# Two more weight buffers in a hybrid decoder kernel, and its attention steps three k-steps later

## The chip, the cores and the metric

The kernel runs on the eight cores of one Trainium2 chip. Each core computes 64 of the 512 tokens and writes its own 64 rows; there is no collective. The metric is the device time in microseconds of the slowest core, as the median of several runs. The profile is of one execution, taken on the slowest core of that execution (core 5).

## The reference

One decoder layer on x (512 tokens, 2048 features), in float32:

```
u = rmsnorm(x) ; z = u @ w_in
y_rwkv = rwkv7_mixer(shifted z)      # 16 heads of 64: decay, rate and gate from small LoRA
                                     # products, keys normalised per head, a linear recurrence
                                     # over the tokens, group norm, a bonus sum(r*k*r_k)*v, gate
y_fox  = fox_mixer(fq, fk, fv, ff)   # 16 heads of 64: q, k rmsnorm per head,
                                     # softmax(q k^T / 8 + c_q - c_k, causal) @ v
h = x + concat(y_rwkv, y_fox) @ w_out
h = h + square(relu(rmsnorm(h) @ w_ff1)) @ w_ff2
h = h + sigmoid(rmsnorm(h) @ w_ple_gate) * (p @ w_ple_proj)
out = rmsnorm(h)
```

A core needs keys and values of all tokens up to its own, so every core computes them for a window of 512 tokens, and everything else for its 64 tokens alone.

## The kernel before, in words

**Start.** The projections that only the own tokens need (r, the output gate's features, fq) run on `w_first`, streamed in 16 pieces (L562 to L565). The table of constants `cst` and the first weight tiles follow on the same queue.

**The loop.** Thirty-four tiles of 128 columns of `w_in` (two small ones, then k, v, fk and fv for eight pairs of heads) are multiplied with the whole window. Each tile is split into a high and a low part (ACT L958, POOL L1510), and TensorE does three matmuls for each of 16 k-tiles: L833, L834 and L835. These three together are a k-step, or hook. After hook n every engine calls its share of the side work due at n. There are 544 hooks in the loop, and some more behind it. Each engine executes its list in order, and semaphores join the lists. The hook numbers come from tables at the head of the file: `FEATURES` (where a pair's features begin), `ALGEBRA` (twelve steps of chunked recurrence algebra for each pair), `SCAN_AT` (the recurrence itself) and `FOX` (where the attention of a pair begins). `meets` (L84) pushes an attention start on until its use of PSUM banks 4 and 5 doesn't coincide with others. The starts are 112, 176, 273, 336, 400, 464, 496 and 536.

**One attention step** (`fox(i, n)` on each engine, n counted from the start) is: square of fk on ACT (n = 0), sums on PE (4, L765), mean, root and reciprocals (DVE L1369, ACT L1057, DVE L1373 in three parts), kh on DVE (10, L1376), logits on PE (13, L769 and L770), mask and maximum on DVE (14 and 15, L1381 to L1385), exponential and scaling on ACT (17 and 19, L1060, L1063), v turned on PE (18, L775) and copied (20, L1066), probabilities turned (23, L781) and copied (24, L1069), heads on PE (27, L788), copied out on ACT (28, L1073).

**Recurrence algebra.** Two lines of it matter here: the state input on PE (step 11, weights `vt`, `wm`) needs wm from DVE (L1342, step 10), and the state step on PE (step 10) needs `ym` from DVE (L1339) and `vt` from ACT (L1047), both of step 9. All small products have the source line L573.

**The tail.** After the loop come the products with w_out, w_ple, w_ff1, w_ff2 and w_gate for 64 tokens. Their weights are 162 chunks of 128 x 2048 floats (1.0486 MB), which go through a ring of 19 slots: 2 spare ones, 3 over the features' tiles, 3 over the algebra's, 8 over x, 3 over the weight tiles. One queue, SP's, issues everything in a fixed order: inside the loop the spare chunks (at units 34 and 38, a unit being eight hooks) and near its end the feature slots; then

```
sp.wait_ge(sg("y_taken"), NPAIR)                                  # then the ALG slots
sp.wait_ge(sg("x_spent"), past("x_spent") + q - X_SLOTS[0] + 1)   # then one X slot each
sp.wait_ge(sg("unit_done"), 2 * NT)                               # then the W slots
sp.wait_ge(sg("side_done"), 2)                                    # L535: then h, p, all other chunks
```

`x_spent` is raised by PE as the last tile uses up x (hooks 521 to 527 and 537 to 543). `side_done` is raised by ACT and DVE when they have done their side work, the last attention step included. A further chunk is issued when its slot has been used (`c_done`). The first seven chunks of the tail's products (L923) stand between the hooks of the last attention step, at `OUT_AT`. The gate product (`GATED`, hook 509, L804 and L805) reads the gate weights `g2a` and `g2b`, which lie over the features' tiles.

Of the kernel before, what the change touches and what calls it, by code (L numbers as in the profile page):

```python
# [17 lines left out]
ALU = mybir.AluOpType  # L18
# [4 lines left out]
P = 128  # L23
# [9 lines left out]
C = 64  # L33
# [41 lines left out]
FEATURE_STEPS, FOX_STEPS = 27, 29  # L75
# [11 lines left out]
def meets(fox):  # L87

    five = [n for scan in SCAN_AT for n in scan] + FEATURES
    four = FEATURES + [f + 8 for f in FEATURES]  # L90
    return (any(fox + a <= n < fox + b for n in five for a, b in ((18, 21), (23, 25)))
            or any(n in (fox + 4, fox + 13, fox + 14, fox + 27, fox + 28) for n in four)
            or any(f + 9 in (fox + 4, fox + 13, fox + 27) for f in FEATURES))
# [3 lines left out]
for _i in range(NPAIR):  # L97
    _at = max([UK * TILE_DONE[TILES.index(("fk", _i))], HOOKS * TILES.index(("fv", _i))] + [_r + FOX_STEPS for _r in FOX[-1:]])
    while meets(_at):
# [5 lines left out]
               + [(f + n, i, 2, kind) for i, f in enumerate(FOX) for n, kind in ((4, "fk_sum"), (13, "logits"), (27, "heads"))])  # L105
BANK5 = sorted([(60, 0, 0, "cq")] + [(f, i, 0, "rate") for i, f in enumerate(FEATURES)]
               + [(n, i, 1, f"scan{k}") for i, scan in enumerate(SCAN_AT) for k, n in enumerate(scan)]
               + [(f + n, i, 2, kind) for i, f in enumerate(FOX) for n, kind in ((18, "fv_turn"), (23, "probs_turn"))])
# [23 lines left out]
OUT_AT = [FOX[-1] + _n for _n in (9, 11, 14, 16, 19, 21, 24)]  # L132
# [21 lines left out]
C_ID, C_ONE, C_BLK, C_SUM = 0, P, 2 * P, 3 * P  # L154
C_EYE2 = 4 * P
C_LVL = C_EYE2 + C
# [24 lines left out]
def constants():  # L181
# [9 lines left out]
    c[:, C_SUM:C_SUM + P] = same  # L191
# [27 lines left out]
def build(nc, xT, x_own, pT, par_in, wa_in, w_tiles, w_first, g2, w_out, w_ff1, w_ff2, w_gate, w_ple, norm_final, consts, amask_in, valid_in, out):  # L219
# [22 lines left out]

    cst = sb("cst", [P, C_COLS], top)
# [32 lines left out]
    SPARE = 2  # L276
# [84 lines left out]
    assert alg + 3 * D * 4 <= end_alg  # L361
    X_SLOTS = range(len(slots), len(slots) + KT // 2)
# [37 lines left out]
    ident, ones, blk, summed, eye2 = const(C_ID, P), const(C_ONE, P), const(C_BLK, P), const(C_SUM, P), const(C_EYE2, C)  # L400
# [76 lines left out]
    with nc.Block() as block:  # L477

        @block.sync
        def _(sp):  # L480
# [20 lines left out]
            for n in range(2 * NT):  # L501
# [9 lines left out]
                if n in (NT, NT + 4):  # L511
                    chunk((n - NT) // 4)
# [38 lines left out]
        def _(pe):  # L551
# [60 lines left out]
            def features(i, n):  # L612
# [148 lines left out]
            def fox(i, n):  # L761
# [4 lines left out]
                if n == 13:  # L766
# [4 lines left out]
                if n == 18:  # L771
# [5 lines left out]
                if n == 23:  # L777
# [5 lines left out]
                if n == 27:  # L783
# [9 lines left out]
            def side(n):  # L793
# [16 lines left out]
                if n == BONUS:  # L810
                    pe.wait_ge(sg("gate_taken"), 1)
                    pe.wait_ge(sg("bonus_parts"), past("bonus_parts") + 1)
                    mm(bank[0][:, :], summed, rk[:, :, :].rearrange(flat), start=True, stop=True).then_inc(sg("bonus_summed"), 1)
# [129 lines left out]
        def _(act):  # L943
# [105 lines left out]
            def fox(i, n):  # L1049
                if n == 0:  # L1050
                    act.wait_ge(sg("fk_ready"), i + 1)
                    if i > 0:
                        act.wait_ge(sg("logits_done"), i)
# [16 lines left out]
                if n == 28:  # L1070
# [66 lines left out]
        def _(dve):  # L1137
# [94 lines left out]
            def features(i, n):  # L1232
# [133 lines left out]
            def fox(i, n):  # L1366
                if n == 4:
                    dve.wait_ge(sg("fk_sums_done"), i + 1)
                    V.tensor_scalar(rf[:, :], s[4][:, :], EPS, None, ALU.add).then_inc(sg("fk_means"), 1)  # L1369
# [7 lines left out]
                if n == 14:  # L1377
# [4 lines left out]
                if n == 15:  # L1382
# [3 lines left out]
                if n == 18:  # L1386
# [29 lines left out]
            for n in range(ALL_HOOKS):  # L1416
# [167 lines left out]
```

## Time and profile before

| what | us |
|---|---|
| median of three runs (1188.25 to 1192.18) | 1191.93 |
| the profiled execution | 1189.91 |
| its span, on core 5 | 1188.1 |
| spans of the eight cores | 1183.0 to 1188.1 |
| PE busy | 979.6 |
| DVE busy | 414.4 |
| ACT busy | 280.6 |
| POOL busy | 169.9 |

The span is the time from the first to the last instruction in the profile; the execution's own time is 1.8 us more. Busy time is a mean over stages that have different limits, so the stages have to be read one by one: the start (to about 90 us), the loop (to about 698 us) and the tail.

### The profile page before, as it was taken

What the parts mean: (1) busy time and instruction counts of PE and PEld (TensorE: products, weight loads), DVE (VectorE), ACT (ScalarE), POOL (GpSimd) and SP (SyncE); (2) the same over time, 40 slices, a digit from 0 to 9 for tenths busy, and PEclk for the clock granted to TensorE, in tenths of its full rate; (3) what the DMA queues carried; (4) which work ended last, traced back from release to release, by engine and by line L of the source; (5) the groups of instructions that cost most, each with busy time, mean ns of one, the idle gap of its engine ahead of it and who ended that gap; (6) DMA issues with size and microseconds to landing.
All of it is one profiled execution on the core that took longest, in us unless ns stands there. A gap on an engine that the chain in (4) does not pass through costs nothing.

```text
span 1188.1 us, 23265 instructions; the slowest of 8 cores (1183.0 to 1188.1 us)
## 1 busy us (share of the span) xinstructions
PE 979.6 (82%) x10420; PEld 571.7 (48%) x10420; DVE 414.4 (35%) x806; ACT 280.6 (24%) x463; POOL 169.9 (14%) x81
## 2 busy tenths in 40 slices
PE   3689998999999999999999999866666666666764
PEld 1237776777787776777777653211111111111221
DVE  2408747557465757486773331000000000000001
ACT  2404524343425333343424321000000000000001
POOL 0004422222232232222322110000000000000000
PEclk9889999899999998999999899999999999999998
DMA  8992221112132211211115499999999999999994
GB/s 248 327 319 93 89 73 55 37 56 73 56 108 71 75 57 54 72 55 57 55 56 183 135 322 318 341 322 341 343 331 337 339 336 333 339 330 334 338 335 150
DMA packets 41346, 234.37 MB, mean 197 GB/s; under 512 B 6384, under 2 KB 6640, under 8 KB 18336
## 3 DMA queue, kind: packets, MB, share of 16 engines
q1 hardware_dynamic: 41248, 232.89, 59.3%
q8 instruction: 83, 1.36, 0.5%
q14 instruction: 15, 0.12, 0.0%
HBM read 232.34 MB, written 0.52 MB: 196 GB/s over the span
## 4 chain that ended last, share of the span: by engine, by line
PE 45%; DMA 42%; DVE 6%; ACT 4%; issue 1%; SPq 1%; POOL 0%; DVEq 0%; ACTq 0%; POOLq 0%
DMA c_raw<-w_ff 31%; PE bank L833 10%; PE bank L573 9%; PE bank L835 9%; PE bank L834 9%; DMA c_raw<-w_gate 6%; DMA f_raw<-w_first 4%; PE bank L923 2%; DMA w_raw<-w_tiles 2%; DVE rn L1252 1%; DVE rf L1373 1%; PE bank L770 1%; PE bank L769 1%; PE bank L619 1%; ACT w_hi L958 1%
## 5 line engine op out<-in xcount | busy, mean ns | idle before, releaser
L1510 POOL TENSOR_TENSOR w_lo<-w_raw,w_hi 128x1024 fp32r<-128x1024 f32 x68 | 164.3, 2417 | 512.7 <-ACT w_hi L958 512.7
L833 PE MATMUL bank<-x_all,w_hi 128*128 128x512 f32 x544 | 236.6, 435 | 1.0 <-POOL w_lo L1510 0.7
L923 PE MATMUL bank<-c_raw,act_op 128*64 128x512 f32 x640 | 157.8, 619 | 76.3 <-DMA c_raw<-w_ff 60.1
L835 PE MATMUL bank<-x_all,w_lo 128*128 128x512 f32 x544 | 214.9, 395 | 0.0
L834 PE MATMUL bank<-x_all,w_hi 128*128 128x512 f32 x544 | 214.4, 394 | 0.0
L923 PE MATMUL bank<-c_raw,hid 128*64 128x512 f32 x512 | 125.6, 608 | 75.2 <-DMA c_raw<-w_ff 74.9
L1454 DVE TENSOR_TENSOR h<-bank,h 128x512 f32<-128x512 f32 x4 | 2.8, 692 | 402.8 <-PE bank L923 402.6
L923 PEld LDWEIGHTS bank<-c_raw,act_op 128*64 128x64 f32 x640 | 43.6, 139 | 186.1 <-DMA c_raw<-w_ff 91.2
L833 PEld LDWEIGHTS bank<-x_all,w_hi 128*128 128x128 f32 x544 | 103.2, 190 | 44.4 <-issue 20.2
L923 PEld LDWEIGHTS bank<-c_raw,hid 128*64 128x64 f32 x512 | 36.9, 137 | 163.3 <-issue 162.7
L835 PEld LDWEIGHTS bank<-x_all,w_lo 128*128 128x128 f32 x544 | 103.1, 190 | 22.9
L834 PEld LDWEIGHTS bank<-x_all,w_hi 128*128 128x128 f32 x544 | 103.7, 191 | 21.2 <-issue 4.6
L958 ACT ACTIVATE w_hi<-w_raw 128x1024 fp32r<-128x1024 f32 x68 | 71.7, 1055 | 145.4 <-PE bank L835 117.9
L562 PE MATMUL bank<-f_raw,x_near 128*64 128x512 f32 (+1 forms) x192 | 42.5, 587 | 32.9 <-DMA f_raw<-w_first 32.9
L1107 ACT ACTIVATE relu<-h 128x512 f32<-128x512 f32 x6 | 3.8, 630 | 207.7 <-DVE h L1454 206.1
L562 PEld LDWEIGHTS bank<-f_raw,x_near 128*64 128x64 f32 x192 | 14.9, 156 | 68.2 <-issue 38.7
L1360 DVE SCALAR_TENSOR_TENSOR st<-bank,ec,ecu 128x64 f32<-128x64 f32 x48 | 13.4, 279 | 85.8 <-PE bank L573 85.7
L1123 ACT ACTIVATE relu<-bank,ss 128x512 f32<-128x512 f32 x8 | 5.5, 687 | 141.5 <-PE bank L923 141.4
L573 PE MATMUL bank<-pm,nt 64*64 64x64 f32 x1024 | 33.7, 223 | 0.0
L1252 DVE RECIPROCAL rn<-rn 128x128 f32<-128x128 f32 x32 | 27.7, 914 | 9.5 <-ACT rn L1017 9.3
L573 PEld LDWEIGHTS bank<-pm,nt 64*64 64x64 f32 x1024 | 28.0, 133 | 3.9 <-issue 3.9
L573 PE MATMUL bank<-x,x 64*64 64x64 f32 x1088 | 28.9, 221 | 0.2 <-DVE v_own L1288 0.2
(262 smaller groups left out, 1182.9 us busy)
## 6 DMA issues: line engine op xcount, KB each, us to landing
c_raw<-w_ff SPq DMA_DIRECT2D x128, 1024.0 KB, 33.9
w_raw<-w_tiles SPq DMA_DIRECT2D x68, 512.0 KB, 3.9
f_raw<-w_first SPq DMA_DIRECT2D x16, 1104.0 KB, 24.2
c_raw<-w_out SPq DMA_DIRECT2D x16, 1024.0 KB, 10.5
c_raw<-w_gate SPq DMA_DIRECT2D x16, 1024.0 KB, 34.4
x_raw<-xT SPq DMA_DIRECT2D x8, 512.0 KB, 21.8
c_raw<-w_ple SPq DMA_DIRECT2D x2, 1024.0 KB, 15.8
cst<-consts SPq DMA_DIRECT2D x1, 1320.0 KB, 29.7
```

Source lines behind the costliest of these rows:

```text
L562: mm(bank[n][ph, 0:width], a, f[:, c0:c0 + width], start=k == 0, stop=k == KT - 1, skip_group_check=True)
L573: return mm(b[o, at:at + C], lhs(i), rhs(i), start=True, stop=True, skip_group_check=True)
L619: mm(s[4][:, :], lora_w[0:64, i * P:(i + 1) * P], tx[0:64, :], start=True, stop=True).then_inc(sg("decay_done"), 1)
L769: mm(s[4][:, :], qbd[:, i, :], kh[:, :], start=True, stop=False)
L833: mm(acc[g % 2][:, :], wh, x_all[:, kt, 0, :], start=kt == 0, stop=False)
L834: mm(acc[g % 2][:, :], wh, x_all[:, kt, 1, :], start=False, stop=False)
L835: last = mm(acc[g % 2][:, :], wl, x_all[:, kt, 0, :], start=False, stop=kt == KT - 1)
L923: last = mm(bank[pair + j][ph, :], a, c_raw[q % RING][:, f], start=q in starts, stop=q in ends, skip_group_check=True)
L958: A(w_hi[:, u % 2, :, :], w_raw[:, u % 3, :, :], ACT.Copy).then_inc(sg("w_hi_ready"), 1)
L1252: V.reciprocal(rn[:, f], rn[:, f]).then_inc(sg("k_inverse"), 1)
L1360: V.scalar_tensor_tensor(st[:, :], s[5][:, 0:C], ec[:, i % 2, c:c + 1], ecu[:, c, :], ALU.mult, ALU.add).then_inc(sg("state_stepped"), 1)
L1510: G.tensor_tensor(w_lo[:, n % 2, :, :], w_raw[:, n % 3, :, :], w_hi[:, n % 2, :, :].bitcast(F32), ALU.subtract).then_inc(sg("w_split"), 1)
```

## The change

It makes room and uses it. The attention's `pr` and `prt` are laid over its `rf` and `kh`; the output `ple` of the per-layer embedding is laid over constants; one of the constant matrices (the block of ones, `summed`) goes, and the block of 1/64 is used in its place with a factor of 64. The room gives a third spare slot. A further ring slot is laid over the gate weights and filled after gate_done. The attention's steps from the logits on come three hooks later (13 to 16 and so on), FOX_STEPS goes from 29 to 32, and the chunks among the last attention's hooks are placed anew. By the tables the attention starts become 113, 177, 273, 337, 417, 464, 496 and 536.

```diff
-FEATURE_STEPS, FOX_STEPS = 27, 29
+FEATURE_STEPS, FOX_STEPS = 27, 32
+LOGITS, FV_TURN, PROBS_TURN, HEADS = 16, 21, 26, 30
...
-OUT_AT = [FOX[-1] + _n for _n in (9, 11, 14, 16, 19, 21, 24)]
+OUT_AT = [FOX[-1] + _n for _n in (9, 11, 13, 18, 20, 23, 25)]
...
-    SPARE = 2
+    SPARE = 3
...
+    rf_at = at[0]
     rf = t512("rf")
     kh = t512("kh")
-    pr = t512("pr")
-    prt = sb("prt", [P, 4, P], at)
+    pr = sb("pr", [P, T], [rf_at])
+    prt = sb("prt", [P, 4, P], [rf_at + T * 4])
...
+    GATE_SLOT = len(slots)
+    slots += [zk_at + 3 * D * 4]
     X_SLOTS = range(len(slots), len(slots) + KT // 2)
...
+    ple = sb("ple", [P, HALF], [cst_at + C_ONE * 4])
...
-                if n in (NT, NT + 4):
+                if n in (NT, NT + 4, NT + 8):
                     chunk((n - NT) // 4)
...
             for q in ALG_SLOTS:
                 chunk(q)
+            sp.wait_ge(sg("gate_done"), past("gate_done") + 1)
+            chunk(GATE_SLOT)
             for q in X_SLOTS:
...
-                    mm(s[4][:, :], summed, sqk[:, :], start=True, stop=True).then_inc(sg("k_sums_done"), 1)
+                    mm(s[4][:, :], blk, sqk[:, :], start=True, stop=True).then_inc(sg("k_sums_done"), 1)
...
-                if n == 13:
+                if n == LOGITS:
                     pe.wait_ge(sg("kh_ready"), i + 1)
...
-                if n == 18:
+                if n == FV_TURN:
...
-                if n == 23:
+                if n == PROBS_TURN:
...
-                if n == 27:
+                if n == HEADS:
...
                     if i > 0:
-                        act.wait_ge(sg("logits_done"), i)
+                        act.wait_ge(sg("heads_done"), i)
                     A(sqf[:, :], zfk[:, :], ACT.Square).then_inc(sg("fk_squares"), 1)
...
-                    V.tensor_scalar(rn[:, :], s[4][:, :], 1e-24, None, ALU.max).then_inc(sg("k_floor"), 1)
+                    V.tensor_scalar(rn[:, :], s[4][:, :], float(HD), 1e-24, ALU.mult, ALU.max).then_inc(sg("k_floor"), 1)
...
                     dve.wait_ge(sg("fk_sums_done"), i + 1)
+                    if i > 0:
+                        dve.wait_ge(sg("probs_turned"), i)
                     V.tensor_scalar(rf[:, :], s[4][:, :], EPS, None, ALU.add).then_inc(sg("fk_means"), 1)
...
-                    V.tensor_tensor(yb[:, :, :], v_own[:, :, :], m8(bank[0][:, :]), ALU.mult).then_inc(sg("bonus_ready"), 1)
+                    V.scalar_tensor_tensor(yb[:, :, :], m8(bank[0][:, :]), float(HD), v_own[:, :, :], ALU.mult, ALU.mult).then_inc(sg("bonus_ready"), 1)
```

The steps of ACT and DVE inside an attention step move with the four new names in the same way (mask and maximum at LOGITS + 1 and + 2, exponential at LOGITS + 4, scaling at LOGITS + 6, the copies at FV_TURN + 2, PROBS_TURN + 1 and HEADS + 1).

## Rows read from the trace of the kernel before

**Rows 1.** The page's busy slices, 40 of 29.7 us: the DMA engines, in tenths.

```profile
DMA  8992221112132211211115499999999999999994
```

**Rows 2.** Windows: PE, PEld, DVE, ACT, POOL busy (instructions), PE clock, DMA share, GB/s.

```profile
668.50:680.00 11.50, 11.22 (x46) 8.15 (x45) 6.18 (x7) 7.59 (x11) 2.39 (x1) 0.91 0.03 11
682.00:717.50 35.50, 34.61 (x156) 19.05 (x156) 10.03 (x14) 7.21 (x13) 5.64 (x4) 1.00 0.98 323
717.50:721.00 3.50, 3.50 (x18) 1.15 (x16) 0.00 (x0) 0.00 (x0) 0.00 (x0) 1.00 0.72 173
721.00:1174.00 453.00, 301.69 (x1272) 89.97 (x1268) 7.47 (x14) 14.43 (x27) 0.00 (x0) 0.98 0.99 333
```

**Rows 3.** Timeline of SP's queue around the loop's end: start, us, what, count.

```profile
654.66 43.51 SPq L498 DMA_DIRECT2D c_raw<-w_out  x11
...
680.56 1.69 SPq L498 DMA_DIRECT2D c_raw<-w_out  x2
...
715.68 1.16 SPq L535 DMA_DIRECT2D h<-x_own  x2
```

**Rows 4.** Waits of SP's queue: us in total, times, longest.

```profile
SPq L535 <- ACTq L1095: 15.3, 1, 15.3
```

**Rows 5.** Waits of PE over the whole span: us in total, times, longest.

```profile
PE bank L769 <- DVE kh L1376: 9.0, 4, 5.2
```

**Rows 6.** Windows of three stalls and what follows; columns as in rows 2.

```profile
202.70:207.90 5.20, 0.03 (x2) 0.01 (x1) 5.20 (x5) 0.00 (x0) 1.72 (x1) 0.84 0.32 101
206.40:216.60 10.20, 8.71 (x25) 4.38 (x27) 7.82 (x19) 1.66 (x2) 0.48 (x1) 0.50 0.08 29
391.55:393.00 1.45, 0.01 (x1) 0.01 (x1) 1.45 (x3) 0.00 (x0) 0.00 (x0) 1.00 0.27 102
463.70:465.60 1.90, 0.00 (x0) 0.00 (x0) 1.90 (x4) 0.00 (x0) 0.00 (x0) 1.00 0.00 0
465.90:472.60 6.70, 6.70 (x11) 3.11 (x11) 2.50 (x7) 0.01 (x1) 0.00 (x0) 0.51 0.00 0
```

**Rows 7.** Timeline of PE: the last pieces of the gate product.

```profile
662.73 0.69 PE L805 MATMUL bank<-gates,g2b 32*128 32x64 f32 x2
```

**Rows 8.** The chain that ended last, at the loop's start: one matmul.

```profile
93.20 0.23 PE bank L835
```

**Rows 9.** Timeline of PE and ACT behind the loop, in brackets the idle time before.

```profile
698.02 3.65 PE L923 MATMUL bank<-c_raw,fox_out 128*64 128x512 f32 x16 [0.30 <-PE bank L835]
702.12 1.12 PE L769 MATMUL bank<-kh,qbd 128*128 128x512 f32 x2 [0.44 <-DVE kh L1376]
...
704.23 3.65 PE L923 MATMUL bank<-c_raw,fox_out 128*64 128x512 f32 x16
...
714.43 1.16 PE L788 MATMUL bank<-prt,vft 128*128 128x128 f32 x8
...
712.67 0.60 ACT L1069 ACTIVATE prt<-bank 128x512 f32<-128x512 f32 x1 [3.57 <-PE bank L781]
```

**Rows 10.** Timeline of DVE and POOL at attention steps 0 and 3.

```profile
202.25 2.72 DVE L1264 TENSOR_TENSOR dif<-ex,av 128x512 f32<-128x512 f32 x1
...
208.96 0.41 DVE L1342 TENSOR_TENSOR wm<-bank,x3t 128x256 f32<-128x256 f32 x1
...
464.81 0.74 DVE L1376 SCALAR_TENSOR_TENSOR kh<-zfk,par,rf 128x512 f32<-128x512 f32 x1
...
202.07 2.35 POOL L1510 TENSOR_TENSOR w_lo<-w_raw,w_hi 128x1024 fp32r<-128x1024 f32 x1 [8.30 <-ACT w_hi L958]
```

**Rows 11.** Timeline of PE behind attention steps 0 and 3.

```profile
216.03 1.23 PE L573 MATMUL bank<-vt,wm 64*64 64x64 f32 x28
...
473.54 0.39 PE L835 MATMUL bank<-x_all,w_lo 128*128 128x512 f32 x1
```

**Rows 12.** Timeline of ACT: a copy ahead of step 2's hook 288, a bank-4 read.

```profile
394.24 0.38 ACT L1047 ACTIVATE vt<-bank 128x256 f32<-128x256 f32 x1
...
564.34 0.69 ACT L997 ACTIVATE lw<-bank,par 128x512 f32<-128x512 f32 x1 [4.14 <-PE bank L619]
```

More of the change, by code:

```diff
@@ L90, in meets @@
     four = FEATURES + [f + 8 for f in FEATURES]
-    return (any(fox + a <= n < fox + b for n in five for a, b in ((18, 21), (23, 25)))
-            or any(n in (fox + 4, fox + 13, fox + 14, fox + 27, fox + 28) for n in four)
-            or any(f + 9 in (fox + 4, fox + 13, fox + 27) for f in FEATURES))
+    return (any(fox + a <= n < fox + b for n in five for a, b in ((FV_TURN, FV_TURN + 3), (PROBS_TURN, PROBS_TURN + 2)))
+            or any(n in (fox + 4, fox + LOGITS, fox + LOGITS + 1, fox + HEADS, fox + HEADS + 1) for n in four)
+            or any(f + 9 in (fox + 4, fox + LOGITS, fox + HEADS) for f in FEATURES))
 FOX = []
@@ L104 @@
 BANK4 = sorted([(14, 0, 0, "q")] + [(f, i, 0, "decay") for i, f in enumerate(FEATURES)] + [(f + 8, i, 0, "k_sum") for i, f in enumerate(FEATURES)]
-               + [(f + n, i, 2, kind) for i, f in enumerate(FOX) for n, kind in ((4, "fk_sum"), (13, "logits"), (27, "heads"))])
+               + [(f + n, i, 2, kind) for i, f in enumerate(FOX) for n, kind in ((4, "fk_sum"), (LOGITS, "logits"), (HEADS, "heads"))])
 BANK5 = sorted([(60, 0, 0, "cq")] + [(f, i, 0, "rate") for i, f in enumerate(FEATURES)]
                + [(n, i, 1, f"scan{k}") for i, scan in enumerate(SCAN_AT) for k, n in enumerate(scan)]
-               + [(f + n, i, 2, kind) for i, f in enumerate(FOX) for n, kind in ((18, "fv_turn"), (23, "probs_turn"))])
+               + [(f + n, i, 2, kind) for i, f in enumerate(FOX) for n, kind in ((FV_TURN, "fv_turn"), (PROBS_TURN, "probs_turn"))])
 def read_of(kind, i):
@@ L151 @@
 N_PAR = sum(w for _, w in PAR.values())
-C_ID, C_ONE, C_BLK, C_SUM = 0, P, 2 * P, 3 * P
-C_EYE2 = 4 * P
-C_LVL = C_EYE2 + C
+C_ID, C_EYE2 = 0, P
+C_ONE = C_EYE2 + C
+C_BLK = C_ONE + P
+C_LVL = C_BLK + P
 C_LVT = C_LVL + C
@@ L190, in constants @@
     c[:, C_BLK:C_BLK + P] = same / HD
-    c[:, C_SUM:C_SUM + P] = same
     c[:, C_EYE2:C_EYE2 + C] = t[None, :] == j[:, None]
@@ L241, in build @@
     top = [(nc.sbuf_base + 63) // 64 * 64]
+    cst_at = top[0]
     cst = sb("cst", [P, C_COLS], top)
@@ L812, in side @@
                     pe.wait_ge(sg("bonus_parts"), past("bonus_parts") + 1)
-                    mm(bank[0][:, :], summed, rk[:, :, :].rearrange(flat), start=True, stop=True).then_inc(sg("bonus_summed"), 1)
+                    mm(bank[0][:, :], blk, rk[:, :, :].rearrange(flat), start=True, stop=True).then_inc(sg("bonus_summed"), 1)
                 for i in range(NPAIR):
@@ L1057, in fox @@
                     A(rf[:, :], rf[:, :], ACT.Sqrt).then_inc(sg("fk_roots"), 1)
-                if n == 17:
+                if n == LOGITS + 4:
                     act.wait_ge(sg("max_ready"), i + 1)
                     A(pr[:, :], pr[:, :], ACT.Exp, bias=nmx[:, :], accum_out=rsum[:, :]).then_inc(sg("exp_done"), 1)
-                if n == 19:
+                if n == LOGITS + 6:
                     act.wait_ge(sg("rsum_inverted"), i + 1)
                     A(pr[:, :], pr[:, :], ACT.Copy, scale=rinv[:, :]).then_inc(sg("probs_ready"), 1)
-                if n == 20:
+                if n == FV_TURN + 2:
                     act.wait_ge(sg("fv_turned"), i + 1)
                     A(vft[:, :, :], m8(s[5][:, :], 4), ACT.Copy).then_inc(sg("vft_taken"), 1)
-                if n == 24:
+                if n == PROBS_TURN + 1:
                     act.wait_ge(sg("probs_turned"), i + 1)
                     A(prt[:, :, :], m8(s[5][:, :], 4), ACT.Copy).then_inc(sg("probs_t_taken"), 1)
-                if n == 28:
+                if n == HEADS + 1:
                     act.wait_ge(sg("heads_done"), i + 1)
@@ L1385, in fox @@
                     V.tensor_scalar(nmx[:, :], mx[:, :], -1.0, None, ALU.mult).then_inc(sg("max_ready"), 1)
-                if n == 18:
+                if n == LOGITS + 5:
                     dve.wait_ge(sg("exp_done"), i + 1)
```

7 lines of the change are left out of this document (3 added, 4 removed).

## The prediction

> **What bounds it now.** I read the busy slices of the page first. The DMA share is low, between 1 and 3 tenths, through the loop over the weight tiles, and 9 from the 24th slice to the last but one [rows 1]. So there are two regimes: a loop set by TensorE, and a tail set by the weight stream. In the windows of the tail the DMA engines are idle at 668.5 to 680 us (share 0.03), full from 682 to 717.5 (0.98), short of work for 3.5 us (0.72, 173 GB/s), and full again from 721 to 1174 at 333 GB/s, while PE is busy for 302 of those 453 us [rows 2]. A chunk is 1.0486 MB, so it costs 1.0486/0.333 = 3.15 us of tail.
>
> SP's queue says what starts that last stretch. SP issues the ALG, X and W slots from 654.66 on, as they come free, then stands 15.3 us at the wait for side_done (L535) behind ACT and goes on at 715.68 [rows 3, 4]. That is the moment at which the ring runs dry. Hence a simple form: **end = side_done + the chunks not yet issued then + a fixed finish.** Now 162 - 19 = 143 chunks are left. Side_done itself hangs on the end of the loop and on the last attention step.
>
> In the loop, PE's waits name one cause that matters: L769, the logits, wait four times for kh from DVE, 9.0 us in all [rows 5]. The windows around them show more than the idle time. An idle of 5.2 us (from 202.7) is followed by 10.2 us at a granted clock of 0.50, which is 1.2 instead of 2.4 GHz, 8.7 us of them busy; one of 1.9 us (from 463.7) by 6.7 us at 0.51; one of 1.45 us (from 391.55) left the clock at 1.00 on this core [rows 6]. Work at half clock loses half its time: 4.35 and 3.35 us. So the three stalls in the loop cost 8.5 us of idling and 7.7 us of clock, 16.2 at most.
>
> **The slots.** SPARE grows from 2 to 3 and a slot over the gate weights' home is added, so RING goes from 19 to 21 and 141 chunks are left at side_done. The third spare chunk is issued at unit 42, in the loop, where the DMA is mostly idle [rows 1]. The gate chunk is issued when gate_done is reached, 662.73 + 0.69 = 663.4 us [rows 7], behind the three ALG chunks and ahead of the idle stretch from 668.5 [rows 2]. What is queued behind that wait on SP are the X slots, the first of which is issued at 680.56 [rows 3], so it holds nothing up. Two chunks at 3.15 us: **6.3 us**. They stay whole even if side_done moves, since the ring is full either way.
>
> The HBM Reference of the Trainium skill (Specifications) gives a core about 358 GB/s when both cores of a pair stream. By that figure two chunks would be 5.9 us and the sum 11.7, an estimate; the row's 333 GB/s is lower.
>
> **The logits three k-steps later.** A k-step is three matmuls of 0.23 us on the chain, 0.69 [rows 8]. Logits cost 2.1 us at full clock (702.12 to 704.23) [rows 9] and twice that at half. But DVE is busy without a gap during each stall [rows 6], so a later place helps only as far as no other product of DVE is due first. The attention starts 112, 176, 336 and 400 move to 113, 177, 337 and 417; the others stay.
>
> *Step 0* (logits from hook 125 to 129). PE leaves hook 125 at 202.7 and reaches hook 128 at 202.7 + 3 x 0.69 = 204.8. There the state input (vt,wm) waits for wm (L1342), which DVE gives at 208.96 + 0.41 = 209.4 [rows 10]. DVE's work ahead of it is the same in the new order, so PE idles 4.6 us in place of 5.2. Then come the state input, about 1.2 us, one k-step and the logits: 213.4 at full clock. Before, all up to hook 128 with the logits was done at 216.03 + 1.23 = 217.3 [rows 11], and hook 129 at 218.0. So 4.6 us would be gained at full clock. But an idle of 4.6 us lies between the 1.9 and 5.2 us that were both followed by half clock, so I take the mean of their losses, 3.85 us, off it: a gain of **0.8 us**, with ends 0 and 4.6.
>
> One DVE operation there, L1264 (both inputs in SBUF), took 2.72 us while POOL split weights from 202.07 for 2.35 us [rows 10]. After the change L1267, with two SBUF inputs too, falls there, and I let it take that wait over. The Trainium skill's SBUF — State Buffer (SBUF: two separate sides) says that GpSimd and such a VectorE operation take turns, the loser standing still for a whole instruction. The trace agrees at 2.72 us; were only reciprocals left beside POOL, that rule would free about 2 us more.
>
> *Step 2* (286 to 289). PE would reach hook 288 at 391.55 + 2 x 0.69 = 392.9, but needs there vt from ACT, whose first half starts at 394.24 and takes 0.38 [rows 12]; the second half follows some 0.5 us later. PE then does the algebra, a k-step and the logits, and is where it was before: **0**, ends -0.5 and 1.4.
>
> *Step 3* (349 to 353). PE leaves 349 at 463.7 and is at 353 after four k-steps, 466.5. Kh was ready at 464.81 + 0.74 = 465.5 [rows 10] and comes some 0.5 us later, as feature copies now go ahead of it: 466.0, in time. Hook 353 with its logits is done at 468.6. Before, its last product started at 473.54 [rows 11] and ended 0.23 us later. Gain **5.2 us** (1.9 idle, 3.3 clock); ends 0 and 5.3.
>
> *Steps 1, 4, 5 and 6* had no stall. Step 4 gets one new neighbour: the decay matmul at hook 432 and the logits at 433 share bank 4, and the logits wait until ACT has read it. ACT read it from 564.34 for 0.69 us [rows 12]; PE needs a k-step of 0.69 from about the same time, so it costs **0.1 us** of handing over, at most the 0.7 of the whole read.
>
> **The end.** Three chunks instead of two go before the last logits: 698.02 + 1.5 x 3.65 = 703.5, which hides the 0.44 us that PE waits for kh today [rows 9]. The logits end at 705.6. From 704.23 to the heads at 714.43 lie five chunks and two turns, 10.2 us; now it is four chunks and the turns, 8.4, so 714.0. But nothing covers ACT's copy of the turned probabilities any more, 0.60 [rows 9] and the handing over: the heads begin at 714.7. Side_done comes **0.3 us** later by the end of the loop; ends 0 and 1.8 (a whole chunk more).
>
> **Small edits.** The constants lose 64 KB of a start that waits for DMA: 0.2 us at 333 GB/s. Scaling the key sums by 64 adds a step inside one DVE instruction, and the bonus becomes a three-operand form: up to 0.1 us beside PE. Shared rf/pr and kh/prt add a wait of DVE for probs_turned and let ACT wait for the heads: ACT waits for the same heads one instruction earlier, and DVE passes its own before the new sums arrive, so 0. If that cover went, the next square of zfk would be late by one head product, 1.2 us [rows 9]. Ple is written into the constants' place after their last use.
>
> **Sum.** 6.3 + 0.8 + 0 + 5.2 - 0.1 - 0.3 + 0.2 = 12.1 us. The profiled execution took 1189.9 us (span 1188.1 and 1.8 around it), so 1177.8; it lies 2.0 under the median of the three runs, 1191.9, so the forecast is **1179.8** as a median, -1.0%. Its own range is 1176 to 1183.
>
> **Rivals.**
> 1. *The stalls only move on.* As in step 2, the next product of DVE ends last at steps 0 and 3 too. For it: DVE has no gap in any of the three windows [rows 6]. Against: at step 3 nothing else is due before hook 353. Then 6.3 + 0.2 - 0.3 = 6.2: 1185.7.
> 2. *The whole 16.2 us go.* It needs wm early at hook 128, against [rows 10]. 1191.9 - 16.2 - 6.2 = 1169.5.
> 3. *The slots do not do what they say*: the two chunks land early, but the tail is paced by something else than its bytes. Against: share 0.99 from 721 to 1174 [rows 2]. The loop alone, 12.1 - 6.3 = 5.8: 1186.1.
> 4. *Slower: new stalls with falls of the clock.* Place: steps 4 and 5, where softmax work on DVE now stands among features, or among algebra steps two or three k-steps apart. A stall like the 1.9 us one costs 1.9 + 3.35 = 5.25 us. With the loop's gain gone too, the second such place makes it slower (10.5 against 6.2); three give 1185.7 + 15.8 = 1201.5. For it: PE has waited where DVE was this full. Against: no wait was seen at these steps.
>
> **Chances.** Forecast 0.57, rival 1 0.22, rival 2 0.08, rival 3 0.06, rival 4 0.07. A measurement of this kernel can tell about 0.5% from no change, here 6 us, a bound at 1186.0. Rivals 1 and 3 sit on it, so half of each counts as faster: faster 0.79, same 0.14, slower 0.07. The range of 1173 to 1187 holds the forecast, rivals 1 and 3 and step 0 at full clock; it leaves out rivals 2 and 4, 0.15.
>
> **What would show it.** Right: 141 chunks issued after the h rows; no L769 wait at step 3 and the clock at 1.00 there; at step 0 a new wait of the state input for wm of about 4.6 us with half clock behind it; a wait for vt at step 2; heads 0.3 us later by the end of the loop. Wrong: a long wait at hooks 430 to 450 or 477 to 495, a gate_done later than the first X release, or a last stretch as long as 143 chunks.

## The result and the profile after

The changed kernel took 1174.71 us as the median of four runs (1172.81 to 1250.98), the kernel before 1192.06 in the same comparison (1188.25 to 1224.7): a ratio of 0.986 with a 95% interval of 0.9825 to 0.9895, or 17.3 us less. The forecast was 1179.8 in a range of 1173 to 1187. The profiled execution took 1172.81 with a span of 1171.0 on core 3, its slowest (before: 1189.91 and 1188.1, on core 5). In most runs on the chips of the experiments one or more pairs of cores, before and after alike, had a lower granted clock (0.81 for 147 to 163 us in the profiled ones) and were some 15 to 18 us longer; so the experiments are compared below by undisturbed cores (clock over the whole run above 0.964 on both cores of a pair) and by executions in which all eight were, while the ratios in their table take in both kinds. By undisturbed cores the change is worth 15.3 and 15.0 us on two chips; by undisturbed executions 16.9 (one against one) and 14.6.

The lines shift by seven or more: L769 is now L776, L573 is L580, L835 is L842, L1342 is L1349, L535 is L542. Waits of PE in the changed kernel, core 3 (us in total, times, longest), which answer to [rows 5]:

```profile
PE bank L580 <- DVE wm L1349: 4.5, 1, 4.5
PE bank L580 <- ACT vt L1054: 2.3, 2, 1.9
...
PE bank L795 <- ACT prt L1076: 0.7, 1, 0.7
PE bank L776 <- DVE kh L1385: 0.6, 1, 0.6
```

The 9.0 us for kh are down to 0.6. In their place stand the wait for wm at step 0, forecast at 4.6 us, the one for vt at step 2, which the forecast named, and ACT's copy of the turned probabilities in front of the last heads, forecast at 0.60. Around step 0 VectorE and GpSimd did this (timeline of the changed kernel, core 3: start, us):

```profile
202.19 0.93 DVE L1382 RECIPROCAL rf<-rf 128x128 f32<-128x128 f32 x1
203.05 2.16 DVE L1274 TENSOR_TENSOR rn<-zv 128x512 f32<-128x512 f32 x1
205.13 1.74 DVE L1382 RECIPROCAL rf<-rf 128x256 f32<-128x256 f32 x1
206.79 1.70 DVE L1279 TENSOR_TENSOR x<-dif,inv 128x512 f32<-128x512 f32 x1
208.42 0.74 DVE L1385 SCALAR_TENSOR_TENSOR kh<-zfk,par,rf 128x512 f32<-128x512 f32 x1
209.08 0.68 DVE L1282 TENSOR_TENSOR x<-ks,inv 128x512 f32<-128x512 f32 x1
209.68 0.41 DVE L1349 TENSOR_TENSOR wm<-bank,x3t 128x256 f32<-128x256 f32 x1
...
202.26 2.40 POOL L1519 TENSOR_TENSOR w_lo<-w_raw,w_hi 128x1024 fp32r<-128x1024 f32 x1 [8.79 <-ACT w_hi L965]
205.61 2.34 POOL L1519 TENSOR_TENSOR w_lo<-w_raw,w_hi 128x1024 fp32r<-128x1024 f32 x1 [0.95 <-ACT w_hi L965]
```

VectorE has no gap. The wm product stands behind three reciprocals and the kh of attention, and behind two operations that took 2.16 and 1.70 us, where L1282, also with two SBUF inputs, takes 0.68: each began while GpSimd was splitting weights. PE waited for wm until 210.15, and the granted clock was at half from 208.2 to 215.1 us (columns as in [rows 2]):

```profile
208.20:215.10 6.90, 4.95 (x37) 3.27 (x37) 6.10 (x17) 0.00 (x0) 0.00 (x0) 0.51 0.24 76
```

The end of the loop and the tail, SP's queue (start, us, what, count) and then its waits, core 3, for [rows 3] and [rows 4]:

```profile
707.59 1.16 SPq L542 DMA_DIRECT2D h<-x_own  x2
```

```profile
SPq L542 <- ACTq L1102: 15.6, 1, 15.6
SPq L503 <- PE bank L812: 5.2, 1, 5.2
```

The h rows, and with them the 141 chunks, leave at 707.59; before they left at 715.68 [rows 3]. SP stands 5.2 us at the new wait for the gate products, ahead of X slots that were not free. The windows of the tail, core 3 (columns as in [rows 2]):

```profile
682.00:709.00 27.00, 26.01 (x116) 12.64 (x116) 10.03 (x14) 7.00 (x11) 1.02 (x2) 1.00 0.99 335
709.00:713.00 4.00, 4.00 (x20) 1.29 (x18) 0.00 (x0) 0.00 (x0) 0.00 (x0) 1.00 0.87 221
713.00:1154.00 441.00, 296.98 (x1264) 89.80 (x1260) 7.46 (x14) 14.42 (x27) 0.00 (x0) 0.99 1.00 336
```

It is the tail of before, full from the h rows to the end, only shorter.

Where the 17 us came from can be counted. Each pair's decay product stands at a fixed hook (48, 102, 157, 212, 267, 322, 377, 432), so the times between their starts, read from each core's timeline and averaged over the eight cores, show every attention step by itself. Below, us for each stretch; the two that hold no step (48.05 and 57.56) are alike everywhere. Each column is one profiled execution; those behind the second are experiments 1, 3 and 4 (second run), told below. The fifth stretch isn't split at hook 432, as step 4's products move across it.

| stretch | before | after | e1 | e3 | e4b |
|---|---|---|---|---|---|
| 102 to 157: step 0 | 72.54 | 70.11 | 72.60 | 70.06 | 66.25 |
| 157 to 212: step 1 | 63.49 | 62.42 | 63.50 | 62.42 | 62.46 |
| 267 to 322: step 2 | 65.09 | 64.75 | 66.04 | 64.73 | 62.93 |
| 322 to 377: step 3 | 67.03 | 64.54 | 67.36 | 64.54 | 62.42 |
| 377 to the h rows: step 4 to the heads | 215.01 | 211.69 | 214.76 | 215.14 | 211.69 |
| h rows to the end | 470.82 | 462.60 | 457.92 | 459.20 | 457.93 |

From before to after the loop gives 2.4 + 1.1 + 0.3 + 2.5 + 3.3 = 9.6, less 0.2 us by which its first decay product came later, and the tail 8.2. The largest gain of the loop, 3.3, lies in a stretch for which the forecast had 0.4 us of loss.

Its windows show where. The first fence is the kernel before, core 5, the second the changed one, core 3; the gate products run from 656.4 to 663.4 and from 650.2 to 656.3:

```profile
655.00:660.00 5.00, 5.00 (x28) 4.06 (x26) 0.69 (x1) 0.63 (x1) 0.00 (x0) 1.00 0.57 151
660.00:665.00 5.00, 5.00 (x14) 3.19 (x14) 0.00 (x0) 0.00 (x0) 0.00 (x0) 0.52 1.01 315
665.00:670.00 5.00, 5.00 (x9) 2.65 (x9) 1.59 (x3) 0.00 (x0) 0.00 (x0) 0.50 0.64 272
```

```profile
650.00:655.00 5.00, 5.00 (x30) 4.07 (x28) 0.00 (x0) 0.33 (x1) 0.00 (x0) 1.00 0.89 257
655.00:660.00 5.00, 5.00 (x15) 3.92 (x15) 0.69 (x1) 0.78 (x1) 0.00 (x0) 0.54 0.99 311
660.00:665.00 5.00, 5.00 (x11) 2.21 (x11) 1.49 (x3) 2.36 (x4) 2.34 (x1) 0.78 0.90 360
```

PE is busy for all of it (the trace models the ends of its products), yet its granted clock falls to 0.50 (1.2 of 2.4 GHz) as the 32 gate products of 64 columns end. Before, the logits of step 6 stood in the same hook, 509, and the clock stayed low for 10.2 us on six cores and 13.7 on two; after, they stand three hooks on, and it is 6.8 on six and 3.4 on two. A us of work at half clock loses half a us. The mean of the eight cores went from 11.1 to 6.0 us at half clock, worth 2.6 of the 3.3 us; another 0.5 is PE's idle time in this stretch, 1.7 us before and 1.1 after.

### The profile page after: what moved, and what is told of

The parts are those of the page before. It is cut to its first block, busy times and chain, and to the rows that moved or that the text cites. A ratio compares the mean times of both kernels' runs of the same rounds, so it can differ in the third digit from the quotient of the medians.

```text
span 1171.0 us, 23272 instructions; the slowest of 8 cores (1161.8 to 1171.0 us)
## 1 busy us (share of the span) xinstructions
PE 971.9 (83%) x10420; PEld 571.5 (49%) x10420; DVE 416.4 (36%) x806; ACT 279.4 (24%) x462; POOL 171.0 (15%) x81
## 4 chain that ended last, share of the span: by engine, by line
PE 49%; DMA 41%; DVE 5%; ACT 2%; issue 1%; SPq 1%; POOL 0%; DVEq 0%; ACTq 0%
DMA c_raw<-w_ff 29%; PE bank L840 11%; PE bank L580 10%; PE bank L842 9%; PE bank L841 9%; DMA c_raw<-w_gate 6%; PE bank L930 4%; DMA f_raw<-w_first 4%; DMA w_raw<-w_tiles 2%; DVE rn L1259 1%; DVE rf L1382 1%; PE bank L626 1%; PE bank L795 1%; PE bank L777 1%; PE bank L776 1%
## 5 line engine op out<-in xcount | busy, mean ns | idle before, releaser
L930 PE MATMUL bank<-c_raw,act_op 128*64 128x512 f32 x640 | 155.3, 613 | 72.5 <-DMA c_raw<-w_ff 57.0
L842 PE MATMUL bank<-x_all,w_lo 128*128 128x512 f32 x544 | 214.3, 394 | 0.0
L842 PEld LDWEIGHTS bank<-x_all,w_lo 128*128 128x128 f32 x544 | 102.9, 189 | 23.0
L1367 DVE SCALAR_TENSOR_TENSOR st<-bank,ec,ecu 128x64 f32<-128x64 f32 x48 | 13.4, 279 | 81.7 <-PE bank L580 81.2
L580 PE MATMUL bank<-pm,nt 64*64 64x64 f32 x1024 | 33.8, 223 | 0.0
L580 PEld LDWEIGHTS bank<-pm,nt 64*64 64x64 f32 x1024 | 28.0, 133 | 3.9 <-issue 3.9
L580 PE MATMUL bank<-x,x 64*64 64x64 f32 x1088 | 29.5, 225 | 0.3 <-DVE v_own L1295 0.2
## 6 DMA issues: line engine op xcount, KB each, us to landing
c_raw<-w_out SPq DMA_DIRECT2D x16, 1024.0 KB, 10.1
```

What stands on the lines that cost most here:

```text
L580: return mm(b[o, at:at + C], lhs(i), rhs(i), start=True, stop=True, skip_group_check=True)
L842: last = mm(acc[g % 2][:, :], wl, x_all[:, kt, 0, :], start=False, stop=kt == KT - 1)
L930: last = mm(bank[pair + j][ph, :], a, c_raw[q % RING][:, f], start=q in starts, stop=q in ends, skip_group_check=True)
L1367: V.scalar_tensor_tensor(st[:, :], s[5][:, 0:C], ec[:, i % 2, c:c + 1], ecu[:, c, :], ALU.mult, ALU.add).then_inc(sg("state_stepped"), 1)
```

## The experiments

Theory: the two halves of the change add; the slots pay by their bytes; the loop pays in the kh stalls of steps 0 and 3, the small vft stall of step 1, and the shorter half-clock stretch behind the gate products. What is left at steps 0, 2 and 3 comes from VectorE, which serves features and attention in the same twenty k-steps. There were twelve runs, three of them before and after again, in three groups of four, each group on one chip beside the kernel before. The results together (b0 and e8 ran once, for their traces, and are told below; mean span of undisturbed cores with its standard error, their number, and the times of executions without a disturbed core):

| kernel | undisturbed cores | undisturbed executions | ratio to before, 95% |
|---|---|---|---|
| group 1: before | 1176.8 ± 0.3 (132) | 1181.9, median of 8 | |
| e1, slots only | 1170.9 ± 0.4 (74) | 1177.9, of 3 | 0.9978 (0.9918 to 1.0039) |
| e2, later steps only | 1167.7 ± 0.4 (62) | 1173.9, of 1 | 0.996 (0.9871 to 1.0048) |
| e3, gate products at 512 | 1163.4 ± 0.6 (40) | 1169.6, of 3 | 0.9899 (0.981 to 0.9988) |
| e4, off the features | 1153.6 ± 0.5 (34) | 1157.5 and 1159.1 | 0.9847 (0.9761 to 0.9933) |
| group 2: before | 1176.7 ± 0.6 (34) | 1183.3, of 1 | |
| a0, changed kernel | 1161.4 ± 0.7 (28) | 1166.4, of 1 | 0.9823 (0.9723 to 0.9924) |
| e5, gate products spread | 1161.0 ± 0.5 (24) | none | 0.9894 (0.9832 to 0.9956) |
| e7, both | 1152.5 ± 0.6 (34) | 1160.2 and 1161.2 | 0.978 (0.9719 to 0.9841) |
| group 3: before | 1176.7 ± 0.3 (98) | 1182.2, median of 7 | |
| a1, changed kernel | 1161.7 ± 0.4 (80) | 1167.6, median of 6 | 0.9873 (0.9814 to 0.9932) |
| e4b, off the features | 1152.7 ± 0.5 (42) | 1157.5, median of 5 | 0.9768 (0.9707 to 0.9829) |
| e9, off and gate early | 1153.5 ± 0.4 (46) | 1159.6, median of 4 | 0.9806 (0.9727 to 0.9885) |

The conclusions rest on the second and third column and on the stretches.

**e1: the slots alone.**

```
-FEATURE_STEPS, FOX_STEPS = 27, 32
-LOGITS, FV_TURN, PROBS_TURN, HEADS = 16, 21, 26, 30
+FEATURE_STEPS, FOX_STEPS = 27, 29
+LOGITS, FV_TURN, PROBS_TURN, HEADS = 13, 18, 23, 27
...
-OUT_AT = [FOX[-1] + _n for _n in (9, 11, 13, 18, 20, 23, 25)]
+OUT_AT = [FOX[-1] + _n for _n in (9, 11, 14, 16, 19, 21, 24)]
```

> The changed kernel with the attention steps' old timing (logits on hook 13, heads on 27); the two new chunk slots, the shared tiles and the smaller constants stay. Theory A (the two parts add, the tail is paced by its bytes): side_done stays where it was before (mean of the cores 714.9 us, at most 0.5 earlier), the four kh waits (9.0 us) are back, and the tail behind side_done is 6.3 us shorter than before by the forecast's 3.15 us a chunk, up to 8.2 by what the two traces of before and after showed (470.8 to 462.6): 1183.5 to 1186, ratio 0.993 to 0.995. Rival B (the tail got shorter because it began at another time, not because it has two chunks less): no change from before, ratio 1.000.

Undisturbed cores 5.9 us under before, executions 4.0 under, both short of the 6.3 to 8.2 expected. The waits of PE are those of before again (core 3):

```profile
PE bank L776 <- DVE kh L1385: 8.8, 4, 5.2
...
PE bank L580 <- ACT vft L1073: 0.9, 1, 0.9
```

The h rows left at 714.1 as a mean, against 714.9 before. Rival B falls: with the loop as it was, the tail still got shorter. The vft line is the stall of step 1 that the forecast overlooked; it is in the kernel before too, and in no kernel with the later steps.

**e2: the later steps alone.**

```
-    SPARE = 3
+    SPARE = 2
...
-    GATE_SLOT = len(slots)
-    slots += [zk_at + 3 * D * 4]
...
-                if n in (NT, NT + 4, NT + 8):
+                if n in (NT, NT + 4):
...
-            sp.wait_ge(sg("gate_done"), past("gate_done") + 1)
-            chunk(GATE_SLOT)
```

> The changed kernel with two spare chunks and no slot over the gate weights (ring of 19, 143 chunks left at side_done, as before); the later attention steps stay. Theory A (parts add): side_done about 9.4 us earlier than before (705.5 as a mean of the cores), the tail behind it as long as before (470.8): 1182 to 1183, ratio 0.992. Forecast's own sizes: 5.6 to 5.8 us, 1186, ratio 0.995. Rival B (an earlier start makes the tail shorter too, chunk count aside): tail 462 to 465 with 143 chunks, 1174 to 1177, ratio 0.986. Rival C (the loop's gain came from the slots freeing something): side_done at 714, ratio 1.000.

Undisturbed cores 9.1 us under before. On them the h rows left at 705.1, 9.8 earlier than in the first trace of before, and the tail took 463.2. That number is rival B's (462 to 465) and not theory A's 470.8, but both were set from the first two traces, taken apart from this group. On this chip 141 chunks took 457.9 us behind the late loop of e1 and 459.2 behind the early one of e3: an earlier start did not shorten the tail, and two chunks more lengthened it by 4.0 to 5.3. So rival B falls, and C with the h rows. 5.9 + 9.1 = 15.0, the changed kernel's gain on the two other chips (15.3 ± 0.9 and 15.0 ± 0.5): the halves add within the errors. By undisturbed executions, three of e1 and one of e2, they are 4.0 and 8.1, 12.1 together, against 14.6 and 16.9; with so few this is open.

**b0 and a0: before and after on one chip.**

> The kernel before, once more and on the chip of the following runs, so that a stretch of 143 chunks can be set beside one of 141 on one chip. If two chunks are worth their bytes at the rate of the stretch (1.0486 MB each), the stretch from the h rows to the end is 6.1 to 6.3 us longer than in the changed kernel on the same chip; if the 8.2 us seen between the first two traces hold something besides the bytes, it is 7.5 us or more.

> The changed kernel itself, on the same chip and in more rounds. The sum by what its first trace showed is 17 to 18 us under the kernel before (9.4 up to the h rows and 8.2 behind them), a ratio of 0.985; by the forecast's own terms 12.1 us, 0.990; by the two halves alone (4.1 us for the slots and 8.1 for the later steps between undisturbed runs), 12.2 us.

The stretch behind the h rows took 464.0 us in b0 and 457.7 in a0 as means of the eight cores, 6.3 apart; 464.6 and 458.2 on undisturbed cores. From 725 to 1150 us these stretches moved 340 and 341 GB/s on core 2 of b0 and core 1 of a0 (338 to 341 and 333 to 342 over all cores), so two chunks are 6.15 us by their bytes. The 8.2 of the first two traces is 2 us more, and the rate does not show them: the same window moved 336 GB/s on every core before, and 333 to 338 after. In this pair they are not there; where they came from is open. The whole gain, 15.3 us by undisturbed cores, lies between the forecast's 12.1 and the first measurement's 17.3.

**e3: the gate products back beside the logits.**

```
-(Y_BEGIN + _n for _n in (2, 3, 4, 4, 7, 8, 9, 9))
+(Y_BEGIN + _n for _n in (2, 3, 7, 4, 7, 8, 9, 9))
```

> The changed kernel with the gate products moved three hooks later, from hook 509 to 512, so that they again share their hook with the logits of step 6, as they did before. Theory H (the clock falls with the gate products, and the logits right behind them kept it down longer; moving the logits away gave back 1.7 to 3.4 us there, a term that the forecast lacks): half clock between 640 and 690 us goes from 6.8 (3.4 on two cores) back to 10.2 on most cores, side_done comes 1.7 to 3.4 us later, 1177 to 1179. Rival R (the shorter stretch at half clock comes from where the loop's other work falls, not from this neighbour): half clock 6.8 as in the changed kernel, side_done within 1 us, 1175.

Windows of e3, core 3, with the gate products at hook 512:

```profile
650.00:655.00 5.00, 5.00 (x23) 4.05 (x23) 0.00 (x0) 0.20 (x1) 2.34 (x1) 0.74 1.00 349
655.00:660.00 5.00, 5.00 (x12) 2.98 (x12) 0.61 (x1) 0.00 (x0) 0.00 (x0) 0.50 0.97 374
660.00:665.00 5.00, 5.00 (x9) 2.12 (x8) 1.91 (x5) 2.72 (x4) 0.00 (x0) 0.50 0.32 129
```

Half clock lasted 13.7 us on all eight cores, more than the 10.2 expected, where the changed kernel has 6.8 on nearly all (also in a0 and a1). The stretch from hook 377 to the h rows took 215.14 against 211.69, 3.4 us more, and all other stretches of the loop are those of the changed kernel. So rival R falls, and the missed term is shown: with the gate products back in the logits' hook, 3.4 us of that stretch are lost again, about the 3.3 that moving the logits away gave there. The whole time of e3 can't be set against the changed kernel's, which did not run in that group; against its own before it gained 13.4 us by undisturbed cores, the changed kernel 15.0 to 15.3 against its own; so 1.6 to 1.9 of the 3.4 us show in the time, with an error of about 1.

**e4 and e4b: attention starts kept off the features.** A start is pushed on while it lies 3 to 19 hooks behind a feature's start:

```
             or any(f + 9 in (fox + 4, fox + LOGITS, fox + HEADS) for f in FEATURES)
+            or any(f + 2 < fox < f + 20 for f in FEATURES))
```

> The changed kernel with the attention starts kept off the features: no start later than 2 and earlier than 20 hooks after a feature's start, so the starts are 122, 177, 287, 342, 417, 464, 496, 536 in place of 113, 177, 273, 337, 417, 464, 496, 536. Theory D (PE's waits at steps 0 and 2, and the kh wait of step 3, come from DVE serving features and attention in the same 20 k-steps): the waits for wm (4.5 us), vt (1.9) and kh (0.6) and the half clock behind them (6.8 us at step 0, 3.4 at steps 2 and 3 on part of the cores) go; side_done 7 to 10 us earlier than in the changed kernel, 1165 to 1168, ratio to before 0.978 to 0.980. Rival E (the feature's own chain on DVE is the bound, with or without attention beside it): the wm wait stays at 3 us or more, side_done within 2 us, 1174 to 1176. Rival F (the waits move to the places the steps went to): other waits of 3 us or more show at hooks 135 to 155 or 300 to 365, no gain.

> The attention starts kept off the features, again, beside the changed kernel on the same chip. By the first run (undisturbed cores 8 us shorter than the changed kernel's, each against its own kernel before): ratio to the changed kernel 0.992 to 0.994. If the first run's gain was the chip's, 0.998 or more.

e4, on the chip of e1 to e3, gained 23.2 us by undisturbed cores against its own before. The longest waits of PE in the loop and the last attention step of e4b, core 3 (its lines are one higher):

```profile
PE bank L581 <- DVE ptm L1307: 2.0, 1, 2.0
...
PE bank L796 <- ACT prt L1077: 0.7, 1, 0.7
```

The waits for wm, vt and kh are gone. What stays at step 0 is a wait for ptm of 2.0 us on seven of the eight cores, with 3.4 us of half clock behind it on four. Step 3 has no idle time of PE, step 2 up to 1.1 us on three cores, and neither has half clock. VectorE and GpSimd at step 0 of e4b, core 3:

```profile
199.18 0.41 DVE L1350 TENSOR_TENSOR wm<-bank,x3t 128x256 f32<-128x256 f32 x1
...
204.56 3.37 DVE L1383 RECIPROCAL rf<-rf 128x128 f32<-128x128 f32 x3
207.97 0.75 DVE L1386 SCALAR_TENSOR_TENSOR kh<-zfk,par,rf 128x512 f32<-128x512 f32 x1
...
209.28 2.30 DVE L1309 TENSOR_TENSOR ptm<-ptm,cst 128x256 f32<-128x256 f32 x1
...
211.95 0.43 DVE L1309 TENSOR_TENSOR ptm<-ptm,cst 128x256 f32<-128x256 f32 x1
...
208.95 2.35 POOL L1520 TENSOR_TENSOR w_lo<-w_raw,w_hi 128x1024 fp32r<-128x1024 f32 x1 [2.31 <-ACT w_hi L966]
```

Attention's reciprocals and kh, 4.1 us of VectorE, now come behind wm. The ptm operation, with two SBUF inputs, took 2.30 us where it began within GpSimd's split, and 0.43 the next time. Theory D holds: undisturbed executions 10.1 us under the changed kernel on the same chip (1157.5 against 1167.6), 24.7 under before; the h rows left at 695.8 as a mean. Rival E falls with the wm wait, rival F as no wait of 3 us or more appeared elsewhere.

**e5, e7 and e9: the gate products spread.** In e5 two pairs of products run in each of four hooks, 509 to 512; e7 is e4 and e5 together; e9 is e7 with the products at 507 to 510.

```
-                if n == GATED:
+                if GATED <= n < GATED + 4:
...
-                    for pair in range(NPAIR):
+                    for pair in range(2 * (n - GATED), 2 * (n - GATED) + 2):
...
-                    last.then_inc(sg("gate_done"), 1)
+                    if n == GATED + 3:
+                        last.then_inc(sg("gate_done"), 1)
```

> The changed kernel with its 32 gate products of 64 columns, which fill 5.5 us of one hook, spread over four hooks, two pairs a hook from 509 on. Theory H2 (the clock falls in or right behind such a run of narrow products though PE never idles): split up, the 6.8 us at half clock between 640 and 690 us go or fall to 3.4, side_done comes 1.7 to 3.4 us earlier, ratio to the changed kernel 0.997 to 0.9985. Rival R2 (any place of these products costs the same, or the logits of step 6, which now stand at the last of the four hooks, bring it back): half clock 6.8 to 13.7 us there, side_done from 0 to 3.4 us later.

> The changed kernel with both: attention starts kept off the features (122, 177, 287, 342, 417, 464, 496, 536) and the gate products spread over four hooks. If the two add, 11 to 13 us under the changed kernel between undisturbed runs (the first gave 11 to 15 alone, the second 1.7 to 3.4); if the spread does nothing or harm, 8 to 11. PE has no wait over 2 us in the loop but one for ptm in step 0's algebra (2.0).

> Attention starts kept off the features and the gate products spread over hooks 507 to 510, so that the last of them stand two hooks ahead of step 6's logits at 512 instead of in the same hook. If the neighbourhood of narrow products and logits keeps the clock down, half clock between 630 and 690 us is 0 on nearly all cores (it was 6.8 on three and 3.4 on one of eight with hooks 509 to 512), side_done 0 to 3 us earlier than with starts kept off the features alone. If the attention steps around it decide, it stays at 3.4 to 6.8 on several cores.

Windows of e5, core 0, and of e9, core 4:

```profile
650.00:655.00 5.00, 5.00 (x23) 3.71 (x22) 2.42 (x4) 0.63 (x1) 1.18 (x1) 1.00 0.55 202
655.00:660.00 5.00, 5.00 (x27) 4.05 (x25) 0.69 (x1) 1.06 (x1) 0.91 (x1) 1.00 0.98 388
660.00:665.00 5.00, 5.00 (x17) 2.64 (x17) 1.47 (x3) 1.95 (x3) 1.44 (x1) 1.00 0.86 321
```

```profile
640.00:645.00 5.00, 5.00 (x19) 4.02 (x18) 0.00 (x0) 0.00 (x0) 0.00 (x0) 0.61 1.00 297
645.00:650.00 5.00, 5.00 (x14) 4.01 (x15) 0.00 (x0) 0.00 (x0) 0.00 (x0) 0.50 1.03 388
650.00:655.00 5.00, 5.00 (x9) 2.14 (x8) 1.38 (x2) 2.04 (x3) 2.34 (x1) 0.52 0.59 231
```

In e5 the half clock went on five cores and shrank to 3.4 us on three, as H2 had it, and hook 432 to the h rows took 151.3 us as a mean of the eight cores, against 153.5 in a0. But the end came only 0.4 ± 0.9 us earlier on undisturbed cores, short of the expected 1.7 to 3.4. In e7 it was 0 on four cores, 3.4 on one and 6.8 on three; in e9, with the last products two hooks ahead of the logits, 0 on two, 6.8 on one, and 10.2 to 13.7 on five. In time e7 lies 8.9 us under a0, in the 8 to 11 expected if the spread added nothing, and not in the 11 to 13. And e9's expectation fails: distance to the logits alone does not decide it. Neither beats e4b beyond the errors (e9 is 8.2 us under a1, e4b 9.0). What decides whether the clock falls there stays open.

**a1: the changed kernel in group 3.**

> The changed kernel again, as the measure for the next two on one chip: ratio to before 0.983 to 0.987.

Undisturbed executions: 1167.6 against 1182.2, 14.6 us, a ratio of 0.988, just above the range expected, as is the 0.9873 of the table.

**e8: the logits three k-steps later still.** Constants 19, 24, 29, 33 and `FOX_STEPS` 35, and the chunks among the last attention's hooks at 9, 11, 13, 16, 21, 23 and 26; writing fk also waits for the kh of the step before.

> The changed kernel with the logits and all that follows three k-steps later still (hooks 19, 24, 29, 33 of a step); the rule for the starts puts the steps at 114, 194, 275, 339, 414, 482, 517 and 552, so the loop's end comes 16 k-steps later, and the whole time is not compared. Theory D (the state input and DVE's crowding are what is late, not the logits' place): the wait for wm stays at 4 to 5 us and that for vt at 1.5 to 2.3, as they stand at fixed hooks; the kh wait of 0.6 at step 3 is gone. Rival L (more room ahead of the logits is the cure): the wm wait falls under 2 us, since DVE may put its softmax work later.

The wm wait came out between the two, at 2.7 us, and the vt wait at 1.2, under what theory D gave; neither theory's numbers hold. VectorE and GpSimd at step 0 of e8, core 2, say why:

```profile
199.65 0.63 DVE L1274 TENSOR_TENSOR rn<-zv 128x512 f32<-128x512 f32 x1
...
201.05 2.01 DVE L1279 TENSOR_TENSOR x<-dif,inv 128x512 f32<-128x512 f32 x1
202.98 1.74 DVE L1382 RECIPROCAL rf<-rf 128x256 f32<-128x256 f32 x1
204.64 1.20 DVE L1282 TENSOR_TENSOR x<-ks,inv 128x512 f32<-128x512 f32 x1
205.76 0.41 DVE L1349 TENSOR_TENSOR wm<-bank,x3t 128x256 f32<-128x256 f32 x1
...
207.16 0.74 DVE L1385 SCALAR_TENSOR_TENSOR kh<-zfk,par,rf 128x512 f32<-128x512 f32 x1
...
199.83 2.68 POOL L1520 TENSOR_TENSOR w_lo<-w_raw,w_hi 128x1024 fp32r<-128x1024 f32 x1 [8.52 <-ACT w_hi L965]
202.94 2.35 POOL L1520 TENSOR_TENSOR w_lo<-w_raw,w_hi 128x1024 fp32r<-128x1024 f32 x1 [0.43 <-ACT w_hi L965]
```

The step starts one hook later (114), so kh comes behind wm here and no longer ahead of it, and L1274 took 0.63 us in place of 2.16, as it began before GpSimd's split. Softmax work is not what made room, as rival L had it: the three reciprocals still stand ahead of wm. The kh wait of the logits is gone, as expected; new are 2.5 us for st and 1.2 for a square of fk. Making the logits later only exchanged one wait for others; e4b shows the cure, which is to keep attention's VectorE work out of the features' hooks.

## Why the prediction was right, and where it was wrong

**The frame held.** End = side_done + chunks left + a fixed finish: 141 chunks leave with the h rows, and e1 and e2 show the two halves adding by undisturbed cores.

**Slots: 6.3 forecast, 5.9 measured** in e1 by undisturbed cores, 6.3 between b0 and a0. By the two chunks' bytes at 341 GB/s it is 6.15. The estimate that the forecast gave from the HBM Reference of the Trainium skill (Specifications), 5.9 us at 358 GB/s, can't be told from it by these runs; the cores' rates here, 333 to 342 GB/s from 725 to 1150 us, are lower than that figure.

**Loop: 5.8 forecast, 9.1 measured** in e2. This is the main error, and it is a sum of five.

- *Step 0, 0.8 forecast, 2.4 measured.* The mechanism was right: the wait goes from kh to wm and is 4.5 us. The clock was mis-sized. The forecast took 3.85 us off for it, the mean of two old stalls. The stretch at half clock shrank from 10.2 to 6.8 us, and it began while PE still waited for wm, so that PE was busy in only 4.95 us of it and lost 2.5 (core 3). With 2.5 in place of 3.85 the forecast's own sum gives 2.1.
- *Step 1, 0 forecast, 1.1 measured.* "Had no stall" was wrong: PE waited 0.9 us for vft there.
- *Step 2, 0 forecast, 0.3 measured:* the kh wait gave way to one for vt, as said. PE was idle for 1.9 us in place of 1.4, and half clock fell from 2.1 to 0.9 us as a mean of the cores.
- *Step 3, 5.2 forecast, 2.5 measured.* "In time" failed, and with it the sign that the clock would be at 1.00 there. A kh wait of 0.6 us was left, and the clock still fell, for 3.4 us on five of eight cores. It was also over-sized, as the row of one core stood for eight: before, cores 2 and 7 had no half clock there at all. In e4b the stretch is 62.42, so the whole loss of before was 4.6 us and 2.1 of it remained.
- *Step 4 to the heads, 0.4 of loss forecast, 3.3 of gain measured.* This is the largest miss: the half clock behind the gate products appears nowhere in the forecast, though it lay in the kernel before at full PE activity. The forecast looked for the clock only behind idle time.

The handing over at bank 4 shows no wait, and the heads' copy shows its 0.7 us as forecast; the heads begin 16.5 us behind the loop's end, before 16.4, where 0.3 more was forecast. A gain of 0.2 us by the smaller constants can't be seen: the first decay product comes at 126.3 us as a mean of the cores, before at 126.1, and the cores of one execution differ by 3 to 4 us.

So an over-sized term (2.7 too much at step 3) and four gains too small or missing (1.6, 1.1, 0.3 and 3.7) partly cancelled: the step that failed most is the clock, which the forecast priced from two stalls and left out where PE did not idle. That 1174.71 fell into the range owes something to its width, as it lies below the forecast's own range of 1176 to 1183. Of the rivals, the first was right of steps 0 and 2, where VectorE's and ScalarE's next products became the wait, but not of the whole; the third falls with e1, and the waits that the fourth needs at steps 4 and 5 did not come. The second (all 16.2 us go) gave 1169.5, as far under the measured time as the forecast was over it, and what it needed did not happen: the wm wait stayed.

The forecast named the row at step 0 that tells the SBUF — State Buffer page of the Trainium skill (SBUF: two separate sides) from chance. By that rule GpSimd and a VectorE operation with two SBUF inputs take turns on a shared port. The traces agree: L1274 took 2.16 us where it began 0.79 us behind the start of GpSimd's split, and 0.63 in e8, where it began 0.18 us ahead of it and the split took 2.68 instead of 2.35. The reciprocals were not held: those of 128 columns took 0.93 us beside the split (at 202.19) and 0.94 clear of it (at 200.79).

## What to carry to other kernels

Read the granted clock along the whole critical stretch and not only behind idle time: a run of narrow products, with no idle time of PE in the trace, was followed here by up to 14 us at half clock. Its length changed with the place of the logits (e3), and in e5 it was gone on five cores; what else decides it is open. When a wait is moved, ask which engine is late, not which product waits: later logits left the wait (4.5 us), and starting attention clear of the feature work took it away, for another 9 to 10 us. Where one core's row prices a stall, look at all eight first, as some may not have it.

## What the runs showed of the hardware that was not expected

The clock falls without idle time that the trace shows: PE busy 5.00 of 5.00 us, granted clock 0.52 and 0.50. It also has a level that is neither 1.2 nor 2.4 GHz. In a1, cores 0 and 1 show it (core 0, columns as in [rows 2]):

```profile
150.00:200.00 50.00, 50.00 (x715) 39.23 (x714) 24.80 (x52) 14.44 (x23) 12.48 (x5) 0.81 0.20 65
...
245.00:260.00 15.00, 15.00 (x258) 12.22 (x257) 6.42 (x20) 4.27 (x7) 4.78 (x2) 1.00 0.19 67
```

The Trainium skill's TensorE: Matmul & The Clock Gate (Part 1: The HAM clock gate) tells of a state of 13/16, 81.2%, for a whole die under load. The level agrees; here it held pairs of cores, not always a die, and ended while the load went on: it lay between about 82 and 245 us, in e8 between 694 and 860.
